# Weights of a hybrid attention and retention layer, laid out in memory by partition

### What is the reference?

```python
mod = silu(cond) @ p['w_mod'] + p['b_mod']
shift, scale, gate = split(mod[:, None, :], 3)
h = layernorm(x, MOD_EPS) * (1.0 + scale) + shift
qa, ka, va, za, qr, kr, vr, zr = split(h @ p['w_in'], IN_SPLITS)
...   # rotary on qa and ka, cached context in front of the keys
oa = diff_attention(qa, k_all, v_all, lam)
oa = rms(oa) * p['subln_g'] * (1.0 - lam_init)
oa = (oa * silu(za)) @ p['w_pa']
...
of, sf = retention_scan(qr, kr, vr, log_g[0], s0f)
ob, sb = retention_scan(reverse(qr), reverse(kr), reverse(vr), log_g[1], s0b)
orr = layernorm(of + reverse(ob), LN_EPS) * p['ret_gn_g']
orr = (orr * silu(zr)) @ p['w_pr']
ga, gr = split(sigmoid(h @ p['w_gate'] + p['b_gate']), 2)
out = (ga * oa + gr * orr) @ p['w_out']
y = layernorm(ALPHA * x + gate * out, LN_EPS) * p['ln_g'] + p['ln_b']
```

### Which lines change?

The host stores `w_mod`, `wa`, `wr` and `wg` as blocks of [128, 8, columns], so that what one partition gets lies in one run of memory: 16 KB for a block of 512 columns, 12 KB for `wr`. Before, it was eight pieces of 2 KB (1.5 KB for `wr`), each a row of 512 (384) columns. For `w_mod` the rows themselves were 3072 columns long, and a block took 512 of them. The buffers on the chip, the number of loads, their order and all waits stay.

```diff
-    d.wmod = din("w_mod", [D, 3 * D])
+    d.wmod = din("w_mod", [6, 128, 8, 512])
...
-    d.wa = din("wa", [8, D, WA_COLS])
-    d.wr = din("wr", [8, D, WR_COLS])
-    d.wg = din("wg", [8, D, 512])
+    d.wa = din("wa", [8, 128, 8, WA_COLS])
+    d.wr = din("wr", [8, 128, 8, WR_COLS])
+    d.wg = din("wg", [8, 128, 8, 512])
...
-    v = d.wa[h].rearrange("(kt p) c -> p kt c", p=128)
-    nc.gpsimd.dma_start(out=t.WA[h % 2], in_=v).then_inc((s.wa_ld0, s.wa_ld1)[h % 2], 16)
+    nc.gpsimd.dma_start(out=t.WA[h % 2], in_=d.wa[h]).then_inc((s.wa_ld0, s.wa_ld1)[h % 2], 16)
...
-        pool.dma_start(out=t.wm[blk], in_=wv[:, :, blk * 512:(blk + 1) * 512]).then_inc(wm_ld[blk], 16)
+        pool.dma_start(out=t.wm[blk], in_=d.wmod[blk]).then_inc(wm_ld[blk], 16)
...
-    v = d.wg[turn % 8].rearrange("(kt p) c -> p kt c", p=128)
     b = wg_buffer(turn)
-    nc.gpsimd.dma_start(out=t.WG[b], in_=v).then_inc((s.wg_ld0, s.wg_ld1, s.wg_ld2)[b], 16)
+    nc.gpsimd.dma_start(out=t.WG[b], in_=d.wg[turn % 8]).then_inc((s.wg_ld0, s.wg_ld1, s.wg_ld2)[b], 16)
...
+    rows = lambda w: np.ascontiguousarray(w.reshape(-1, 8, 128, w.shape[-1]).transpose(0, 2, 1, 3))
+    wm = f(w_mod)[0].reshape(D, 6, 512).transpose(1, 0, 2)
...
-        "wa": wa, "wr": wr, "wg": wg, "w_out": f(w_out)[0],
+        "wa": rows(wa), "wr": rows(wr), "wg": rows(wg), "w_out": f(w_out)[0],
```

More of the change, by code:

```diff
@@ L426, in load_wa @@
 def load_wa(nc, d, t, s, h):
-    v = d.wa[h].rearrange("(kt p) c -> p kt c", p=128)
-    nc.gpsimd.dma_start(out=t.WA[h % 2], in_=v).then_inc((s.wa_ld0, s.wa_ld1)[h % 2], 16)
+    nc.gpsimd.dma_start(out=t.WA[h % 2], in_=d.wa[h]).then_inc((s.wa_ld0, s.wa_ld1)[h % 2], 16)
 def pool_start(nc, d, t, s):
     pool = nc.gpsimd
-    wv = d.wmod.rearrange("(kt p) c -> p kt c", p=128)
     wm_ld = (s.wm_ld0, s.wm_ld1, s.wm_ld2, s.wm_ld3)
     for blk in range(4):
-        pool.dma_start(out=t.wm[blk], in_=wv[:, :, blk * 512:(blk + 1) * 512]).then_inc(wm_ld[blk], 16)
+        pool.dma_start(out=t.wm[blk], in_=d.wmod[blk]).then_inc(wm_ld[blk], 16)
     load_wa(nc, d, t, s, 0)
@@ L480, in load_gate @@
 def load_gate(nc, d, t, s, hf):
-    wv = d.wmod.rearrange("(kt p) c -> p kt c", p=128)
-    nc.gpsimd.dma_start(out=(t.WA[0], t.wm[3])[hf], in_=wv[:, :, 2048 + hf * 512:2048 + (hf + 1) * 512]).then_inc(
+    nc.gpsimd.dma_start(out=(t.WA[0], t.wm[3])[hf], in_=d.wmod[4 + hf]).then_inc(
         (s.wa_ld0, s.wgm_ld)[hf], 16)
@@ L1090, in load_wr @@
 def load_wr(nc, d, t, s, h):
-    v = d.wr[h].rearrange("(kt p) c -> p kt c", p=128)
-    nc.gpsimd.dma_start(out=t.WR[h % 2], in_=v).then_inc((s.wr_ld0, s.wr_ld1)[h % 2], 16)
+    nc.gpsimd.dma_start(out=t.WR[h % 2], in_=d.wr[h]).then_inc((s.wr_ld0, s.wr_ld1)[h % 2], 16)
 def rope(nc, t, s, h, kind, a):
@@ L1801 @@
     consts = _consts()
+    rows = lambda w: np.ascontiguousarray(w.reshape(-1, 8, 128, w.shape[-1]).transpose(0, 2, 1, 3))
+    wm = f(w_mod)[0].reshape(D, 6, 512).transpose(1, 0, 2)
     shared = {
-        "w_mod": f(w_mod)[0], "bmT": np.ascontiguousarray(np.repeat(f(b_mod)[0][:2 * D].reshape(16, 128).T[:, :, None], 2, axis=2)),
+        "w_mod": rows(wm), "bmT": np.ascontiguousarray(np.repeat(f(b_mod)[0][:2 * D].reshape(16, 128).T[:, :, None], 2, axis=2)),
         "bgrow": np.ascontiguousarray(np.broadcast_to(f(b_mod)[0][None, None, 2 * D:], (128, 2, D))),
-        "wa": wa, "wr": wr, "wg": wg, "w_out": f(w_out)[0],
+        "wa": rows(wa), "wr": rows(wr), "wg": rows(wg), "w_out": f(w_out)[0],
         "bgT": np.ascontiguousarray(f(b_gate)[0].reshape(16, 128).T),
```

### What did one profiled run look like?

The page is one execution under the profiler, slowest core; times in us unless marked ns, Lnnn a source line. Parts: engine busy times, 40 slices in busy tenths (PEclk is TensorE's granted clock), DMA queues, the critical chain, the costliest instruction groups (busy, mean ns, idle before and its releaser), DMA issues.

```text
span 1077.1 us, 26598 instructions; the slowest of 8 cores (1069.6 to 1077.1 us)
## 1 busy us (share of the span) xinstructions
PE 946.8 (88%) x9250; PEld 641.9 (60%) x9360; DVE 573.1 (53%) x1497; ACT 550.8 (51%) x830; POOL 362.8 (34%) x519
## 2 busy tenths in 40 slices
PE   1256998999989899898999889999999899999995
PEld 1245556666666666566666578888888543444462
DVE  1276447456564745655474536565565521224788
ACT  1187584865656566565657536666666511211110
POOL 2246224143322514333262112222222277623332
PEclk9998899999999999999999989999999999999998
DMA  9996130030301203030152302222255056788973
GB/s 171 211 281 127 33 55 6 12 51 2 60 2 27 35 12 50 2 60 3 26 75 27 55 2 36 36 36 37 36 74 124 6 86 110 106 179 142 183 184 146
DMA packets 58176, 78.25 MB, mean 73 GB/s; under 512 B 5568, under 2 KB 48320, under 8 KB 57792
## 3 DMA queue, kind: packets, MB, share of 16 engines
q0 software_dynamic: 42640, 38.80, 27.6%
q1 hardware_dynamic: 13536, 37.30, 10.5%
q10 hardware_dynamic: 1872, 0.44, 0.3%
HBM read 103.80 MB, written 11.53 MB: 107 GB/s over the span
## 4 chain that ended last, share of the span: by engine, by line
PE 69%; DVE 11%; issue 8%; DMA 7%; ACT 3%; POOL 1%; DVEq 0%; SPq 0%; ACTq 0%; POOLq 0%
PE PS L1533 14%; PE PS L855 12%; PE PS L1236 11%; PE PS L789 10%; PE PS L834 6%; PE PS L786 4%; PE PS L1241 4%; DMA s_wm<-w_mod 3%; PE PS L1579 3%; DMA s_XT<-xs 3%; DVE s_on L1078 2%; DMA s_WG<-wg 1%; DVE s_rs L1019 1%; ACT s_onr L1348 1%; DVE s_oa L1049 1%
## 5 line engine op out<-in xcount | busy, mean ns | idle before, releaser
L908 ACT ACTIVATE s_E<-PS 128x1024 bf16<-128x1024 f32 x304 | 298.5, 1020 | 179.1 <-PE PS L834 170.2
L855 PE MATMUL PS<-s_vS,s_E 128*128 128x129 bf16 x2176 | 171.1, 221 | 3.9 <-DVE s_oa L1049 3.8
L855 PEld LDWEIGHTS PS<-s_vS,s_E 128*128 128x128 bf16 x2176 | 133.9, 98 | 56.8 <-issue 36.7
L789 PE MATMUL PS<-s_hTa,s_WA 128*128 128x512 bf16 x520 | 141.2, 379 | 4.4 <-DVE s_hTa L608 0.9
L1131 POOL TENSOR_TENSOR s_ss<-s_ss,s_eps 128x2 f32<-128x2 f32 x48 | 9.5, 199 | 261.8 <-DVE s_o L1053 261.8
L1533 PE MATMUL PS<-s_hTa,s_WG 128*128 128x512 bf16 (+1 forms) x408 | 90.0, 372 | 5.8 <-DVE s_innT L1409 2.9
L834 PE MATMUL PS<-s_qT,s_kT 64*128 64x256 bf16 x1088 | 88.1, 273 | 3.5 <-ACT s_E L908 3.5
L1236 PE MATMUL PS<-s_WR,s_hTa 128*128 128x256 bf16 x768 | 89.9, 273 | 0.0
L1545 ACT ACTIVATE s_ta<-PS,s_bgTh 128x512 f32<-128x512 f32 (+1 forms) x26 | 17.0, 654 | 139.3 <-PE PS L1533 135.2
L1236 PEld LDWEIGHTS PS<-s_WR,s_hTa 128*128 128x128 bf16 x768 | 73.7, 98 | 7.9
L1101 POOL TENSOR_TENSOR s_rs<-s_rs,s_ropeS 128x512 f32<-128x512 f32 x48 | 60.7, 1265 | 36.3 <-DVE s_rs L1019 36.0
(11 more groups left out here) (182 smaller groups left out, 1716.5 us busy)
## 6 DMA issues: line engine op xcount, KB each, us to landing
s_WG<-wg POOLq DMA_DIRECT2D x16, 1024.0 KB, 11.5
s_XT<-xs SPq DMA_DIRECT2D x20, 512.0 KB, 12.5
s_WA<-wa POOLq DMA_DIRECT2D x8, 1024.0 KB, 12.0
s_WR<-wr POOLq DMA_DIRECT2D x8, 768.0 KB, 10.9
s_X<-xs SPq DMA_DIRECT2D x12, 512.0 KB, 7.3
y<-s_Z SPq DMA_DIRECT2D x11, 512.0 KB, 5.1
s_wm<-w_mod POOLq DMA_DIRECT2D x5, 1024.0 KB, 27.0
s_Z<-w_out SPq DMA_DIRECT2D x8, 512.0 KB, 5.2
```

The source lines that it names most:

```text
L789: ins = pe.matmul(PS[:, b, :], lhsT=W[:, x, c0:c0 + 128], rhs=hcols(t, x, a * 512, 512), start=(x == 0), stop=(x == 7))
L855: ins = pe.matmul(PS[:, 4 + qt, m * 256:m * 256 + 129], lhsT=E[:, m, j, qt * 128:(qt + 1) * 128], rhs=vap, start=(kp == 0 and j == 0 and m ...
L908: act.activation(out=t.E[gs % 3], in_=PS[:, b:b + 2, :].rearrange("p m (j q) -> p m j q", j=2), func=AF.Exp, scale=0.125).then_inc(s.ex, 1)
```

### What were the times without the change?

| | |
|---|---|
| time, median of 3 runs | 1076.9 us (1075.97 to 1082.16) |
| profiled execution, its own time | 1078.11 us |
| its span on the slowest core | 1077.1 us |
| spans of the 8 cores | 1069.6 to 1077.1 us |
| TensorE matmul busy | 946.8 us (88%) |
| VectorE, ScalarE, GpSimd busy | 573.1, 550.8, 362.8 us |
| software queue | 42640 packets, 38.80 MB, 27.6% of 16 engines |
| hardware queue of the large loads | 13536 packets, 37.30 MB, 10.5% |
| packets under 2 KB, under 8 KB, of 58176 | 48320, 57792 |

### What was expected?

TensorE bounds the middle; loads hold the start and one wait in the last stage. Gains of 3.5 us on early weight packets, 1 us on the rest of the start and 1 us at the end, about 5 us: 1072 us, range 1063 to 1080.

### Faster or slower?

Slower: a run takes 0.8% more time than it did.

The changed kernel takes 1086.5 us (median of 6 runs, 1085.94 to 1087.33) against 1077.8 us for the kernel before beside it: a ratio of 1.008, with a 95% interval of 1.0064 to 1.0096. It is 8.7 us slower.

The account below looks back on a forecast made before the run.

Parts of the forecast that it names:

- Long packets move the weights faster: At the start, weight packets reach 20.4 instead of 17.7 bytes per ns; 26.5 us of queue time shrink some 13%, 3.5 us.
- The last stage gives back 1 us, at most 2.5: In the last stage, TensorE waited 2.5 us for a gate weight load; at most that returns, 1 us counted.
- The middle does not change: In the kernel's middle, TensorE is the bound and the weight loads are hidden; no gain was counted there.
- The start gains 3.5 and 1 us: At the start, 3.5 us from faster weight packets ahead of 37 us, and 1 us more from the rest.
- The strongest way to the other side: At the start, 16 KB packets taking turns delay tokens by half of 15.25 us; less 5 us gained, near 1080 us.
- GpSimd's issue time stays at 0.93 us: On GpSimd, each load issue cost about 0.93 us and was expected to stay so.

### Why was the prediction wrong?

The prediction said 1072 us, 5 us faster; the kernel took 1086.5 us, 8.7 us slower, above the stated range of 1063 to 1080. The main cause of the 8.7 us: with w_mod in runs of 16 KB, a DMA engine is held 0.70 us by each of its packets, and the queues take turns by the packet. ScalarE's 13 small constants, 117 packets per engine, got one turn per 0.90 us from 8 to 32 us, where they had had one per 0.14 us. The last of them landed 47.4 us after its issue instead of 13.3, at 64.2 us, and VectorE, which waits for all of them before it makes shift and scale, stood still for 21.08 us. With that wait alone moved behind the token tiles the kernel took 1078.5 us; with w_mod alone put back in rows, in pieces of 2 KB, 1076.7 us; with w_mod by partition but padded so that its packets are 2 KB again, 1077.6 us. With w_mod alone changed it took 1087.3 us. None of these kernels beats the 1077.8 us of the kernel before beyond the noise.

Point by point:

- **Long packets move the weights faster: right.** The forecast took 13% off the software queue's time, 3.5 us up to the landing of w_mod's third block. SyncE's first rope load, which waits for that block, was issued at 31.6 us instead of 36.2 in the mean of the cores, 4.6 us sooner. It bought nothing: w_mod's last matmuls then stood behind the transposes of a late token tile. Over the whole kernel the queue's time fell by 24%, from 297 to 227 us of 16 engines.
- **The last stage gives back 1 us, at most 2.5: too small.** The cap was the 2.5 us that TensorE waited for one gate load on core 4. That core's last stage became 4.3 us shorter: 2.5 us of wait, and 1.7 us because the granted clock no longer fell behind it (0.87 and 0.96 in the two slices of 10 us from 890 us before, 1.00 now). In the mean of the cores it was 1.9 us.
- **The middle does not change: right.** From the first exponential to the first gate matmul core 4 took 737.7 us before and 737.3 after.
- **The start gains 3.5 and 1 us: wrong, and the failing step.** It took the two big pieces of the chain that ended last, w_mod and the tokens, for the whole of what could bound the start, and gave them 3.5 + 1 us of gain (with the last stage 5.5, entered as 5). VectorE's wait for the constants was not in the chain, because it ended long before it was needed: the constants had landed by 23 us and shift was made at 47.66. A landing with 25 us to spare came 41 us later. Instead of a gain of 4.5 us, attention started 11.7 us later in the mean over the cores.
- **The strongest way to the other side: right mechanism, wrong victim, too cheap.** The forecast said that queues might take turns by the packet and that tokens would then come late, by 7.6 us, for 1080 us. They do take turns, and the tokens do come late: VectorE started the fourth tile 10.3 us later than before in the mean of the cores. But the tokens cost the smaller part, the 3.3 us that remained at the start when the constants' wait was moved away; the constants held 8.4 us. The counts to see it beforehand were in the trace: from 8 to 20 us the weights' queue had sent 1414 packets and the constants' 1348, nearly one for one. Multiplying the weights' packet of 0.116 us by 8 would have given an estimate of 0.93 us for the constants' new pace, against the 0.90 us measured.
- **GpSimd's issue time stays at 0.93 us: wrong, and without effect.** An issue of `wg` took 585 ns instead of 929. GpSimd does not set the end here.

### What carries over to other kernels?

When transfers from several queues run side by side, each packet that another queue sends costs one packet of the longest stream: count the packets of the small transfers, multiply by the time of the longest packet, and see who waits for the last one. That is an upper bound, as the long stream may end first: here 97 packets per engine were still to go at 8 us, 97 x 0.90 = 87 us, and they took 56, for there were only 40 long packets per engine. A small load that everything waits for should have landed before a stream of long packets begins, or its wait should stand where its value is first used and not be shared with a dozen others. The second was run here (1078.5 us), the first was not. A bulk load that has to leave room for small ones can keep short packets at the same layout with a little padding (1077.6 us), and then it also keeps the old time of its loads. The chain of work that ended last shows only the waits that bind now; a wait that was over in time must be looked for in the program, with what it has to spare.

### What did the runs show of the hardware?

- One unbroken run of 16 KB in memory, read as float32 and written as 8 KB of bfloat16, is one packet: 8592 packets in the changed kernel where there were 42640. At the start, beside the other queues, it takes 0.70 us (8 to 32 us) against the 0.116 us of a 2 KB run (3 to 37 us), 6 times as long for 8 times the bytes.
- The turns between three queues were even to within 1%: 429, 426 and 429 packets in 24 us. With 64 bytes between its pieces of 2 KB, a load of the same order in memory is short packets again: 1370 of them in 12 us, 1414 in the kernel before.
- A wait of TensorE can cost more than its length: behind 2.48 us without work core 4 lost another 1.7 us to a granted clock of 0.87 from 890 to 900 us and 0.96 from 900 to 910. It need not: core 3 of the kernel before waited 4.1 us in two waits, and its clock stayed at 1.00 from 880 to 1040 us.
- Long packets of one queue reach back into the engine that issues on another. ScalarE's last two issues of constants took 7.12 and 8.27 us instead of 0.61 and 0.70, and its first activation came at 26.46 us instead of 11.63. With w_mod padded the two issues took 0.76 and 0.70 us again. The Trainium skill, DMA: Bandwidth & Descriptors, section "Issuing engines are not separate DMA queues", states that transfers started by any engine end up on the same 16 DMA engines and that starting them from several saves only the issuing time, usually small. Here the issue itself grew to 8.27 us.
- An issue by GpSimd's software queue became shorter with fewer runs: 585 ns against 929 ns for `wg`.
